# Two-layer hybrid decoder trunk on eight cores: normalisation in quarters, contraction tiles of x one by one, weight splits moved, first loads in full rows

### What does this kernel compute?

```python
for i in range(DEPTH):                                   # DEPTH = 2
    ff1 = swiglu(x, ffn_w_gate[i, 0], ffn_w_up[i, 0], ffn_w_down[i, 0])
    x = layer_norm(ALPHA * x + 0.5 * ff1, ln_g[i, 0], ln_b[i, 0])
    if i % 2 == 0:                                       # gated spatial mixing and windowed attention
        h = x @ ab_w_in[j]
        ...
        mix = jnp.concatenate([att, sgu], axis=-1) @ ab_w_out[j]
    else:                                                # short gated convolution
        mix = short_conv_mixer(x, sc_w_in[j], sc_conv_w[j], sc_w_out[j])
    x = layer_norm(ALPHA * x + mix, ln_g[i, 1], ln_b[i, 1])
    ff2 = swiglu(x, ffn_w_gate[i, 1], ffn_w_up[i, 1], ffn_w_down[i, 1])
    x = layer_norm(ALPHA * x + 0.5 * ff2, ln_g[i, 2], ln_b[i, 2])
    x = x + (p[i] @ ple_w_proj[i]) * jax.nn.sigmoid(x @ ple_w_gate[i])
```

### What does the change do?

- **Norms.** The row is normalised in four quarters of 256 features, the first by VectorE and the others by ScalarE. The tiles of x have their turned copies in three banks (two tiles, two tiles, four tiles) rather than two. VectorE scales and splits tiles 0 to 3 one at a time; tiles 4 to 7 are turned inside the next job, behind its first tile's products (`late`), and are then scaled and copied by ScalarE in pairs.
- **Weight splits.** VectorE no longer splits a slab between the first normalisation and the last tile of its own four. For group M, slab `last + 2` is split ahead of the statistics, and ScalarE copies `last + 3` ahead of the deviation; for group O, VectorE splits `last + 2` behind its four tiles, and ScalarE copies `last + 3` behind its own.
- **Fillers.** Fewer before and after the turns, four between them. In the first layer's third norm half of the embedding's projection stands between the turns.
- **Start.** x is loaded by one transfer and the first two slabs by one each, instead of halves and quarters; 26 products on a zeroed tile stand ahead of the first product.

```diff
--- before
+++ after
...
-        FIRST_X_BANKS, X_BANKS = {"E": (0, 1), "M": (2, 3)}, {"M": (7, 2), "O": (7, 2)}
+        FIRST_X_BANKS, X_BANKS = {"E": (0, 1), "M": (2, 0, 3)}, {"M": (7, 6, 2), "O": (7, 6, 2)}
         OUT_BANKS = ((3, 5), (3, 4))
-        PLE_BANKS, GATE_BANKS = ((4, 5), (4, 1)), (0, 6)
+        PLE_BANKS, GATE_BANKS, ADDED_BANKS = ((4, 5), (4, 1)), ((0, 1), (0, 3)), (7, 2)
...
-        IDLE_BANK, AFTER_TURN = 6, 14
-        BEFORE_TURN = {(0, 1): 22, (0, 2): 0, (1, 0): 22, (1, 1): 38, (1, 2): 20}
+        IDLE_BANK, BETWEEN_TURNS, AFTER_TURN, WARM_START = 0, 4, 3, 26
+        BEFORE_TURN = {(0, 1): 15, (0, 2): 0, (1, 0): 15, (1, 1): 26, (1, 2): 4}
...
+        def x_tile(banks, d, n):
+
+            if d < 2:
+                return bank[banks[0]][:, d * n:(d + 1) * n]
+            if d < PER:
+                return bank[banks[1]][:, (d - 2) * n:(d - 1) * n]
+            return bank[banks[2]][:, (d - PER) * n:(d - PER + 1) * n]
...
         def _(sp):
-            def load_x(h):
-                sp.dma_start(x[:, h * PER:(h + 1) * PER, :], xT[:, h * PER:(h + 1) * PER, :]).then_inc(x_loaded[h], 16)
-
-            def load_head(i):
-                c = slice(i * PIECE, (i + 1) * PIECE)
-                sp.dma_start(raw[0][:, c], weights[0][:, c]).then_inc(head_loaded[i], 16)
-
-
-            load_x(0)
-            load_head(0)
-            load_head(1)
-            load_x(1)
-            load_head(2)
-            load_head(3)
-
-            for half, signal in enumerate((second_loaded, loaded[1])):
-                c = slice(half * SLAB // 2, (half + 1) * SLAB // 2)
-                sp.dma_start(raw[1][:, c], weights[1][:, c]).then_inc(signal, 16)
+            sp.dma_start(x[:, :, :], xT).then_inc(x_loaded, 16)
+            for n in range(2):
+                sp.dma_start(raw[SLOT[n]][:, :], weights[n]).then_inc(loaded[SLOT[n]], 16)
...
+            act.wait_ge(x_loaded, 16)
             for h in range(QUADS):
-                act.wait_ge(x_loaded[h], 16)
                 k = slice(h * PER, (h + 1) * PER)
                 nc.scalar.activation(x_hi[:, k, :], x[:, k, :], ACT.Copy).then_inc(first_hi, 1)
+            act.wait_ge(loaded[0], 16)
+            for h in range(QUADS):
                 for i in (2 * h, 2 * h + 1):
-                    act.wait_ge(head_loaded[i], 16)
                     c = slice(i * PIECE, (i + 1) * PIECE)
                     nc.scalar.activation(w_hi[:, 0, c], raw[0][:, c],
                                          ACT.Copy).then_inc(head_hi if i < HEAD - 1 else hi_ready, 1)
-            for half, (arrived, signal) in enumerate(((second_loaded, second_hi), (loaded[1], hi_ready))):
-                act.wait_ge(arrived, 16)
+            act.wait_ge(loaded[1], 16)
+            for half, signal in enumerate((second_hi, hi_ready)):
                 c = slice(half * SLAB // 2, (half + 1) * SLAB // 2)
                 nc.scalar.activation(w_hi[:, 1, c], raw[1][:, c], ACT.Copy).then_inc(signal, 1)
...
             def norm(layer, which, last, banks, next_func):
 
-                i, r = 3 * layer + which, X_OF[layer, which]
+                i, r, first = 3 * layer + which, X_OF[layer, which], (layer, which) == (0, 0)
                 g = "O" if (layer, which) in PACKED else "M"
+                n, src = TOK[g], x_banks(layer, which)[g]
                 split_to(last + 2)
                 if g == "O":
                     for h, (signal, count) in enumerate(((half_summed, i + 1), (slab_used, last + 1))):
                         act.wait_ge(signal, count)
                         nc.scalar.activation(fold[0:OWN, h * HALF:(h + 1) * HALF], bank[banks[g][h]][OWN:2 * OWN, :],
                                              ACT.Copy).then_inc(low_copied, 1)
+                elif not first:
+                    split_to(last + 3)
                 deviation(g, i)
-                normalise(g, i, 1, banks)
-                if (layer, which) != (0, 0):
-                    split_to(last + 3)
-                refresh(g, i, 1, r, x_banks(layer, which))
-                if next_func is not None:
-                    split_to(last + 4)
-                    warm(next_func)
-                if (layer, which) == (0, 0):
+                for q in (1, 2, 3):
+                    normalise(g, i, q, QUARTER, banks, normed_ready[g][q])
+                act.wait_ge(x_turned[g], PIECES * i + PIECES)
+                for p in range(2):
+                    for d in (PER + 2 * p, PER + 2 * p + 1):
+                        ins = scale_tile(cols(x, d, g), x_tile(src, d, n), i, d)
+                    ins.then_inc(xT_ready[g][1], 1)
+                    act.wait_ge(xT_ready[g][1], 2 * r - 1 + p)
+                    k = slice(PER + 2 * p, PER + 2 * p + 2)
+                    nc.scalar.activation(x_high(k, g), x[:, k, AT[g]:AT[g] + n], ACT.Copy).then_inc(x_hi_ready[g][1], 1)
+                if first:
 
                     split_to(last + 3)
                     deviation("E", i)
                     act.wait_ge(spatial_ready, 2)
                     for h in range(QUADS):
-                        normalise("E", i, h, banks)
+                        normalise("E", i, 2 * h, HALF, banks, normed_ready["E"][h])
                     split_to(last + 4)
                     for h in range(QUADS):
-                        refresh("E", i, h, r, x_banks(layer, which))
+                        refresh_early(h, FIRST_X_BANKS)
+                else:
+                    split_to(last + 3)
+                    if next_func is not None:
+                        warm(next_func)
+                    split_to(last + 4)
...
             def norm(layer, which, last, banks):
 
                 i, r, first = 3 * layer + which, X_OF[layer, which], (layer, which) == (0, 0)
-
-                split_to(last + (2 if (layer, which) == (0, 2) or first else 1))
                 g = "O" if (layer, which) in PACKED else "M"
                 n = TOK[g]
+
+                split_to(last + (1 if g == "O" else 2))
 
                 def whole_sums(h):
 
...
                 link(sum_statistics(g, banks, 1))
                 aggregate(g, QUADS, var_ready[g])
                 dve.wait_ge(std_ready[g], i + 1)
-                scale_and_shift(g, shift_ready[g])
-                nc.vector.tensor_scalar(normed[g][0:n, 0:HALF], sums(g, banks, 0), stats2[g][0:n, 0:1],
+                link(nc.vector.reciprocal(dev[g][0:n, 1:2], dev[g][0:n, 0:1]))
+                nc.vector.tensor_scalar(normed[g][0:n, 0:QUARTER], sums(g, banks, 0)[:, 0:QUARTER], stats2[g][0:n, 0:1],
                                         dev[g][0:n, 1:2], ALU.subtract, ALU.mult).then_inc(normed_ready[g][0], 1)
-                if which == 2:
+                shift_of(g, shift_ready[g])
+                src = x_banks(layer, which)[g]
+                for d in range(PER):
+                    if d % 2 == 0:
+                        dve.wait_ge(x_turned[g], PIECES * i + d // 2 + 1)
+                    nc.vector.tensor_scalar(cols(x, d, g), x_tile(src, d, n), gb[:, 0, i, d:d + 1],
+                                            gb[:, 1, i, d:d + 1], ALU.mult, ALU.add).then_inc(xT_ready[g][0], 1)
+                    dve.wait_ge(xT_ready[g][0], 4 * r - 3 + d)
+                    nc.vector.tensor_copy(x_high(d, g), cols(x, d, g)).then_inc(x_hi_ready[g][0], 1)
+                    dve.wait_ge(x_hi_ready[g][0], 4 * r - 3 + d)
+                    low(x_low(d, g), cols(x, d, g), x_high(d, g), x_lo_ready[g][0])
+                if g == "O":
                     split_to(last + 2)
-                dve.wait_ge(x_turned[g], QUADS * i + 1)
-                src = tiles(x_banks(layer, which)[g][0], PER, n)
-
-                def scale_tile(d):
-                    return nc.vector.tensor_scalar(cols(x, d, g), src[:, d, :], gb[:, 0, i, d:d + 1],
-                                                   gb[:, 1, i, d:d + 1], ALU.mult, ALU.add)
-
-                def pair_high(p):
-                    dve.wait_ge(xT_ready[g][0], 2 * r - 1 + p)
-                    nc.vector.tensor_copy(x_high(slice(2 * p, 2 * p + 2), g), pair(x, p, g)).then_inc(x_hi_ready[g][0], 1)
-
-                def pair_low(p):
-                    dve.wait_ge(x_hi_ready[g][0], 2 * r - 1 + p)
-                    k = slice(2 * p, 2 * p + 2)
-                    low(x_low(k, g), pair(x, p, g), x_high(k, g), x_lo_ready[g][0])
-
-                scale_tile(0)
-                scale_tile(1).then_inc(xT_ready[g][0], 1)
-                scale_tile(2)
-                pair_high(0)
-                scale_tile(3).then_inc(xT_ready[g][0], 1)
-                pair_low(0)
-                pair_high(1)
-                pair_low(1)
-                if not first:
-                    split_to(last + (3 if which == 2 else 2))
-                dve.wait_ge(x_hi_ready[g][1], r)
-                k = slice(PER, DT)
-                low(x_low(k, g), quad(x, 1, g), x_high(k, g), x_lo_ready[g][1])
+                for p in range(2):
```

(117 more changed lines are left out.)

61 lines of the change are left out of this document (37 added, 24 removed).

### What does the profiler show before the change?

How to read it: one execution, slowest core, us unless ns; L and a number is a source line. 1 busy time by engine, 2 the same in 40 slices (tenths; PEclk the granted TensorE clock), 3 DMA queues, 4 the chain that set the end, 5 groups by cost and what they waited for, 6 DMA issues and landing times.

```text
span 617.5 us, 7735 instructions; the slowest of 8 cores (615.1 to 617.5 us)
## 1 busy us (share of the span) xinstructions
PE 580.2 (94%) x3021; PEld 414.2 (67%) x3021; DVE 493.2 (80%) x523; ACT 421.0 (68%) x481; POOL 7.5 (1%) x14
## 2 busy tenths in 40 slices
PE   2999999999999989999999999999999989788996
PEld 2999999977667757555665556566576665455663
DVE  3578777754367878898897888889878989999895
ACT  4665566543348767777775877777847669799874
POOL 1001000000000010000000000000000000000000
PEclk9999999999999998999999999999999999899998
DMA  8999999746559964999999999999999999999930
GB/s 245 325 292 334 341 338 325 248 142 205 177 171 309 320 211 174 299 326 342 340 342 342 314 334 341 341 338 335 322 341 338 337 345 327 332 343 337 341 132 17
DMA packets 27972, 180.07 MB, mean 292 GB/s; under 512 B 4893, under 2 KB 5215, under 8 KB 6561
## 3 DMA queue, kind: packets, MB, share of 16 engines
q1 hardware_dynamic: 27937, 179.59, 87.3%
HBM read 179.31 MB, written 0.26 MB: 291 GB/s over the span
## 4 chain that ended last, share of the span: by engine, by line
PE 72%; DVE 17%; ACT 7%; issue 2%; DMA 1%; SPq 0%; DVEq 0%; ACTq 0%
PE bank L1180 16%; PE bank L1181 16%; PE bank L1182 16%; DVE w_lo L768 12%; PE bank L1349 11%; PE bank L1351 5%; ACT w_hi L456 5%; PE bank L1418 2%; PE bank L1299 2%; DMA x<-xT 1%; PE bank L1247 1%; PE bank L1244 1%; PE bank L1215 1%; ACT L461 1%; PE bank L1457 0%
## 5 line engine op out<-in xcount | busy, mean ns | idle before, releaser
L768 DVE TENSOR_TENSOR w_lo<-raw,w_hi 128x2048 fp32r<-128x2048 f32 x167 | 377.8, 2287 | 57.1 <-ACT w_hi L456 56.3
L456 ACT ACTIVATE w_hi<-raw 128x2048 fp32r<-128x2048 f32 x167 | 314.2, 1909 | 42.5 <-PE bank L1182 39.4
L1349 PE MATMUL bank<-x_parts,w_hi 128*128 128x388 f32 x352 | 107.2, 374 | 11.9 <-DVE w_lo L773 11.2
L1180 PE MATMUL bank<-w_hi,x_parts 128*66 128x512 f32 (+3 forms) x288 | 112.4, 390 | 1.0 <-DVE w_lo L768 0.9
L1182 PE MATMUL bank<-w_hi,x_parts 128*66 128x512 f32 (+3 forms) x288 | 111.7, 388 | 0.0
L1181 PE MATMUL bank<-w_lo,x_parts 128*66 128x512 f32 (+3 forms) x288 | 111.6, 387 | 0.0
L1351 PE MATMUL bank<-x_parts,w_lo 128*128 128x194 f32 x352 | 91.0, 259 | 0.0
L1349 PEld LDWEIGHTS bank<-x_parts,w_hi 128*128 128x128 f32 x352 | 68.6, 195 | 12.4 <-issue 11.5
L1351 PEld LDWEIGHTS bank<-x_parts,w_lo 128*128 128x128 f32 x352 | 69.6, 198 | 0.0
L1180 PEld LDWEIGHTS bank<-w_hi,x_parts 128*66 128x66 f32 (+1 forms) x288 | 40.3, 140 | 25.5 <-DVE w_lo L768 2.1
L1182 PEld LDWEIGHTS bank<-w_hi,x_parts 128*66 128x66 f32 (+1 forms) x288 | 40.0, 139 | 25.2
(11 more groups left out here) (177 smaller groups left out, 567.1 us busy)
## 6 DMA issues: line engine op xcount, KB each, us to landing
raw<-weights SPq DMA_DIRECT2D x167, 1024.0 KB, 16.3
raw<-weights SPq DMA_DIRECT2D x4, 256.0 KB, 8.4
raw<-weights SPq DMA_DIRECT2D x2, 512.0 KB, 9.3
x<-xT SPq DMA_DIRECT2D x2, 388.0 KB, 6.5
sgu_gain<-sgu_gb SPq DMA_DIRECT2D x1, 512.0 KB
spatial_E<-sgu_wT SPq DMA_DIRECT2D x1, 264.0 KB
outT<-x SPq DMA_DIRECT2D x2, 128.0 KB, 2.0
spatial_M<-sgu_wT SPq DMA_DIRECT2D x1, 136.1 KB
```

Of the source, the lines that this page charges most:

```text
L456: nc.scalar.activation(w_hi[:, n % RING, :], raw[SLOT[n]][:, :], ACT.Copy).then_inc(hi_ready, 1)
L768: nc.vector.tensor_tensor(w_lo[SLOT[n]][:, :], raw[SLOT[n]][:, :], w_hi[:, s, :].bitcast(F32), ALU.subtract).then_inc(lo_ready, 1)
L1180: nc.tensor.matmul(out, a_hi, w_hi[:, n % RING, c], start=start, stop=False)
L1349: nc.tensor.matmul(bank[b][:, 0:2 * WIN], w_hi[:, f % RING, c], x_parts[:, k, :, :].rearrange("p s t -> p (s t)"), start=(k == 0), stop=False)
```

### How fast was the old version?

| | |
|---|---|
| time, median of 3 runs | 619.96 us (619.4 to 620.12) |
| profiled execution: its own time, and the span of its slowest core | 619.38 us, 617.5 us |
| PE busy | 580.2 us, 94% of the span |
| DVE (VectorE) busy | 493.2 us, 80% |
| ACT (ScalarE) busy | 421.0 us, 68% |
| bytes moved by DMA | 180.07 MB, mean 292 GB/s |
| chain that ended last, by engine | PE 72%, DVE 17%, ACT 7%, issue 2%, DMA 1% |

### What was expected?

Bound at each norm: the chain from statistics to x's first split tile; in the last, the weight split equally. Terms -2 - 1.5 + 0 + 2 + 1.5 + 6 = +6, taken as +5: 625 us, 8 in 10 between 619 and 630.

### Did it help?

The edit cost 2.0% of the run time.

The changed kernel takes 632.76 us (median of four runs, 631.63 to 634.0) where the kernel before took 620.04 us in the same comparison (619.4 to 622.31). The ratio is 1.0203, with a 95% interval of 1.0177 to 1.0229: slower by about 12.7 us. In some executions the cores of one die are granted a lower clock and take longer; such executions are left out of every kernel time and ratio here, and on one chip, where one die did so throughout, only the four cores of the other die are compared.

The account below looks back on a forecast made before the run.

Parts of the forecast that it names:

- The start gives 2 us: Start of the kernel: 26 products on zeros should have TensorE at full pace for the first slab; -2 us (-1 to -4).
- The norm behind layer 1's first FFN gains 1.5 us from quarters and single tiles: Norm behind layer 1's first FFN: quarters and single tiles take about 1.5 us off between first normalisation and first product.
- Behind the attention mixer the same gain is eaten by the split ahead of the statistics, 0 in all: Norm behind the attention mixer: the second slab's 2.3 us split, now ahead of the statistics, eats the gain; 0.
- Ahead of the first embedding 2 us are lost, ahead of the packed FFN 1.5: Embedding norm: second gate slab's low part behind all x tiles, +2; packed-FFN norm: ScalarE splits third slab after x, +1.5.
- The last norm loses 6 us: the first product comes 1.3 us later, the second slab's 5.4 us later, and the two slabs behind keep the delay: Last norm: late split moves first product 601.70 to about 603, late turns and copy move 604.57 to about 610; +6.
- The first norm costs nothing: Norm behind the first layer's first FFN: the prediction gave it no term, so nothing was added or taken off.
- I take +5, as the late pieces may overlap better.: Whole kernel: the terms' sum of +6 us is lowered to +5 for possible better overlap of the late pieces.
- The clock: Experiments' rival for the last norm: fewer fillers slow TensorE; fillers there would give 4 us less or more; no chance given.
- VectorE's single tiles: Experiments' rival: the single tiles of x on VectorE are the main cause of the loss; no chance given.
- A cost that lies in the rest of the change: Experiments' rival: quarters, single tiles or fewer fillers cost by themselves; 627 us or more with both put back; no chance given.

### Why the kernel became slower by more than twice what was predicted

**The main cause.** The change makes the end of the kernel a ladder of waits that crosses three engines. In the last norm VectorE splits the embedding gate's first weight slab only behind its four tiles of x; the second half of x is turned only behind the first products on that slab; ScalarE's tiles wait for those turns; ScalarE's copy of the second slab stands behind the tiles; VectorE's split of it follows, and then its product. From the first product to the second slab's product that is 1.87 us to ScalarE's first tile, 1.88 us of tiles, 1.92 us to the end of the copy and 2.35 us to the end of the split: 8.0 us (609.38 to 617.40), where it was 2.9 us before (601.70 to 604.57). From the projection slab's split to the end of the span the last norm and the embedding took 34.1 us instead of 25.7. The kernel before with this order alone, in the last norm only, was slower by 7.6 us (ratio 1.0122, 1.0096 to 1.0147), out of about 12.7 us for the whole change. In the changed kernel, with all turns of the last norm put back ahead of the job 28.4 us are left of the 34.1, with its weight splits put back in their old order 28.3, with both put back 27.1.

ScalarE stood idle for 5.94 us at the head of this ladder, while its copy of the second slab, which needs nothing of x, stood behind the tiles in program order and ran at 613.13. The Trainium skill, Perfetto Trace Analysis, section "Tensor Engine Instruction (MATMUL, LD_WEIGHTS)", says that ScalarE's and VectorE's queues are strictly first in, first out, and that only TensorE may pull its weight loads ahead. By that rule the copy could not pass the waiting tiles, and the trace agrees: it started at 613.13 us, behind the last of ScalarE's work on the tiles (0.31 us from 612.91).

**What failed in the prediction.** Its sum was +6 us, taken as +5; the stretches measured +13.3. The mechanism of the last norm, its largest term, was right, but the term was too small: +6 predicted, +7.9 measured. All six other stretches came out worse than predicted as well, by 0.5 to 1.3 us each, one of them a norm that stood in no term. Two costs were left out throughout: TensorE's clock behind the new waits (about 1.2 us in the norm ahead of the first embedding, 1.3 us in the last), and ScalarE's larger part of each normalisation (three quarters of the row in three operations, 1.47 to 1.58 us, where one half took 0.78 to 0.81).

**Point by point.**

- *The start gives 2 us.* The step failed in size: 0.9 us, with -3.0 to +2.9 between the cores. The products do run at full pace from the first slab on (0.36 us each from 14.0 us on, where they took 0.58 us until 19.6). Two things were left out of the sum. The first low part is ready 3.0 us later, now that the loads come in one piece (median of the cores 11.9 us, before 9.0), and the products on zeros, ending late as the forecast had allowed for, hold up the first product by another 1.1 us on the slowest core; it starts at 12.5 us instead of 9.1 (medians). And with TensorE ahead, the slabs behind become the limit: on the slowest core ScalarE waited 2.65 us for the fourth slab's transfer, up to 22.09 us, and TensorE 1.93 us for a low part, up to 28.95 us.
- *The norm behind layer 1's first FFN gains 1.5 us from quarters and single tiles.* Right, somewhat less: 1.0 us. From the first normalisation to the first product it took 1.96 us instead of 3.16.
- *Behind the attention mixer the same gain is eaten by the split ahead of the statistics, 0 in all.* The mechanism was right, the size too small: +1.1 us. VectorE now splits three slabs in a row ahead of the statistics instead of two. On five cores the aggregate of the statistics comes 1.84 us later (counted from the second of these splits), and the shorter way from there to x makes good all but 0.57 us of it for the first product. On the other three, where some products ahead of the norm ran at the lower pace (0.63 us) in the kernel before, it comes 1.18 us later and the first product 0.10 us earlier. Behind that product the four late turns stand inside the job and take 0.4 us of TensorE. On the slowest core the products behind then ran at the lower clock (granted 0.50 from 243 to 246 us, after TensorE had stood idle for 2.12 us), which makes it the core that lost most, 2.3 us.

```profile
232.34 6.70 DVE L778 TENSOR_TENSOR w_lo<-raw,w_hi 128x2048 fp32r<-128x2048 f32 x3 [1.37 <-ACT w_hi L450]
238.96 1.28 DVE L917 BATCH_NORM_STATS2 stats_M<-bank 66x6 f32<-66x512 f32 x2
```

The timeline of VectorE in the changed kernel, above: 6.70 us of splits run up to the start of the statistics.

- *Ahead of the first embedding 2 us are lost, ahead of the packed FFN 1.5.* 3.3 and 2.1 us were. In the first the cause was right: the product on the second gate slab waits 2.51 us for its late split. What was left out is the clock behind this wait: on six cores it was granted 0.76 as a mean of 346 to 353 us and the norm cost 3.1 to 3.3 us; on the two where it stayed at 1.00 the norm cost 2.1 us, as predicted. In the second the predicted wait, for the third slab copied late, is 0.87 us only; the larger one, 1.75 us, is for the low parts of the late tiles, which VectorE takes behind the second slab's split:

```profile
346.46 2.28 DVE L778 TENSOR_TENSOR w_lo<-raw,w_hi 128x2048 fp32r<-128x2048 f32 x1
348.80 0.69 PE L1181 MATMUL bank<-w_hi,x_parts 128*66 128x512 f32 x1 [2.51 <-DVE w_lo L778]
```

```profile
516.95 0.42 PE L1256 MATMUL bank<-w_lo,x_parts 128*64 128x512 f32 x1 [1.75 <-DVE x_parts L783]
```

The first fence is the timeline of VectorE and PE of the changed kernel in the norm ahead of the first embedding: the second gate slab's low part is begun 6.91 us behind the aggregate of the statistics, where it was begun 4.14 us behind it before. The second is PE's in the norm ahead of the packed FFN: it waits for the late tiles' low parts (0.64 us before).

- *The last norm loses 6 us: the first product comes 1.3 us later, the second slab's 5.4 us later, and the two slabs behind keep the delay.* The mechanism was right, and it is the mis-sized term that cost most: +7.9 us. Counted from the projection's last product, the first product came 1.75 us later and the second slab's 6.9 us later. The forecast had 7 us from the first product to the second slab's (603 to 610), which less 1.90 us for the copy and 2.28 us for the split leaves 2.8 us for the late turns and ScalarE's tiles; these took 3.75 us, 1.87 up to the first tile, as the turns stand behind the two passes of the first tile's product, and 1.88 for the tiles. The delay also grew behind that product instead of being kept. The two remaining splits end 5.46 us after it (617.40 to 622.86; before, 4.7 us), as ScalarE had copied the third slab ahead of that product's time before (601.75 to 603.65 us, its table load behind it) and now copies the third and fourth only behind the table load (616.44 to 620.13); and TensorE, on the slowest core, ran at half its clock (granted 0.51) from about 608 to 622 us, where it had 1.00 before. Fillers that gave the clock back took 1.3 us off.
- *The first norm costs nothing.* It stands in no term, and cost 0.8 us on every core. The traces show it, though no run isolates it: the eight turns stand there in a row between other products, and as ScalarE hands over its three quarters one after another (1.47 us, where its one half took 0.78), they hold TensorE for 1.43 us instead of 0.66.

```profile
181.21 0.66 PE L1299 MATMUL bank<-cst,normed_M 66*128 66x66 f32 x8
```

```profile
179.79 1.43 PE L1305 MATMUL bank<-cst,normed_M 66*128 66x66 f32 x8
```

The first fence is the timeline of PE on core 4 of the kernel before, the second that of the kernel after.

- *"I take +5, as the late pieces may overlap better."* This step was wrong in direction. The pieces are in series by their semaphores and by each engine's order, so in the last norm there was nothing to overlap. There and ahead of the first embedding the splits that moved out of the way of the norm's tiles did not find idle time elsewhere: they became the next wait.

**What the rivals were worth.** The clock: 1.3 us of some 8 in the last norm. VectorE's single tiles: with turns and splits put back they cost nothing there, as the last norm took 27.1 us with single tiles and with pairs. A cost that lies in the rest of the change: with turns and splits put back in every norm behind the first, and VectorE's tiles in pairs again, 2.7 us are left (ratio 1.0044, 1.0030 to 1.0059). Of these 1.4 us lie in the last norm, and there the traces point to the quarters: ScalarE's three take 1.58 us where its half took 0.81, and its copy of the third slab stands 1.3 us further behind the statistics. What quarters, the smaller number of fillers and a slower clock in one stretch of the mixer have of the rest stays open.

### What carries over to other kernels?

Before moving work "out of the chain", follow the new place to the next consumer. A weight split taken out of the wait for x is due a few microseconds later for the product that uses it, and if x's second half, turned late, stands on the other engine ahead of the next split, two moves that are cheap apart make one ladder. At the end of a kernel, where no later work absorbs a delay, price a move by walking the whole ladder, engine by engine and in each engine's program order, to the last slab, and add no discount for overlap without a row that shows idle time for it. Price also what a new wait does to TensorE's clock behind it, and what one operation costs when it is cut into several.

### What did the runs show of the hardware?

- TensorE's granted clock fell to its lower level (1.2 of 2.4 GHz, 0.51 as a mean of 608 to 622 us) in the last norm of the changed kernel, while it stood idle (3.85 us up to 609.38). A product of 512 columns then took 0.63 us instead of 0.39 and followed the one before it after 0.43 us instead of 0.23. Yet giving the clock back was worth 1.3 us, since the low parts of the weights set the pace. In the norm ahead of the first embedding, with the same wait of 2.51 us on all eight cores, the clock fell on six and stayed at 1.00 on two.
- In a few stretches the granted clock was at neither of its two levels, with TensorE busy throughout: with turns and splits put back in all norms behind the first, and VectorE's tiles in pairs, it was 0.81 from 200 to 212 us (0.85 as a mean of 200 to 215 us), and 1.00 in the same stretch of the changed kernel. No run here tells what sets it.
- Work cut into smaller operations takes longer on both engines: ScalarE took 0.53 us each for normalisations of 64 x 256 (1.58 us for three) and 0.81 us for one of 64 x 512; VectorE took 0.41 and 0.53 us for the same two shapes, and 3.06 us to scale and split four tiles of x one by one, where the same tiles in pairs took 1.89 us.
